# The order of VectorE's weight split and routing steps in the first expert layer of a decoder block

### What does this kernel compute?

```python
qp = (xt @ w_q).reshape(T, 8, 128)                       # 8 heads
s1 = einsum('thd,hnd->thn', qp[..., :64], sub_k1)        # scores of 128 row keys
s2 = einsum('thd,hnd->thn', qp[..., 64:], sub_k2)        # scores of 128 column keys
v1, i1 = top_k(s1, 16); v2, i2 = top_k(s2, 16)
cand = (v1[..., :, None] + v2[..., None, :]).reshape(T, 8, 256)
vals, flat = top_k(cand, 16)
experts = e1 * 128 + e2                                  # taken from i1, i2 by flat
gates = softmax(vals)
hid = gelu(einsum('cd,chkd->chk', xc, u_tab[experts]))   # first expert layer
out = einsum('chk,chkd->cd', gates * hid, v_tab[experts])
```

### What does the change do?

In every slot of `hidden`, VectorE does the low split of the unit three ahead first, and then the routing part and the table step of the slot; the scaling of a pair keeps its place at the end. The other engines' programs are the same.

```diff
             def hidden(i, routes=False, one=False, two=False):
                 for k in range(8):
+                    lo(i * 8 + (U0 + k + AHEAD), k + AHEAD)
                     if routes:
                         route(i * 2 + k // 4, k % 4)
                     if k < 5 and one:
@@ -1480,7 +1481,6 @@
                         if first and k == 0:
                             dve.wait_ge(rt_out, 2)
                         picks_hot(tb, k // 4, I_T2 - I_T1 if first else tb - 1)
-                    lo(i * 8 + (U0 + k + AHEAD), k + AHEAD)
                     if k % 2 == 1:
```

### What did one profiled run look like?

How to read it: one execution, slowest core, us unless ns; L and a number is a source line. 1 busy time by engine, 2 the same in 40 slices (tenths; PEclk the granted TensorE clock), 3 DMA queues, 4 the chain that set the end, 5 groups by cost and what they waited for, 6 DMA issues and landing times.

```text
span 2517.2 us, 38290 instructions
## 1 busy us (share of the span) xinstructions
PE 2448.6 (97%) x14430; PEld 2170.8 (86%) x14430; DVE 1502.1 (60%) x2035; ACT 1142.3 (45%) x1013; POOL 134.8 (5%) x151
## 2 busy tenths in 40 slices
PE   7999999999999889999999999999999999999997
PEld 6888888888877779999999999999988888888885
DVE  5535676565545443888998766664455555555453
ACT  5534655554544334545455544444343444333432
POOL 0012223000000000000000000000000000000000
PEclk9999999999999999999999999999999999999998
DMA  7755666444365444565656655556667666666762
GB/s 274 268 193 202 213 212 214 156 153 159 139 232 204 174 156 169 191 213 198 201 189 220 220 215 219 216 226 247 250 225 255 238 240 243 233 252 232 250 233 100
DMA packets 84668, 530.23 MB, mean 211 GB/s; under 512 B 9856, under 2 KB 10112, under 8 KB 30448
## 3 DMA queue, kind: packets, MB, share of 16 engines
q1 hardware_dynamic: 58464, 423.65, 47.2%
q0 software_dynamic: 14896, 59.12, 6.9%
q10 hardware_dynamic: 11232, 46.37, 4.6%
HBM read 480.87 MB, written 48.23 MB: 210 GB/s over the span
## 4 chain that ended last, share of the span: by engine, by line
PE 87%; DVE 6%; ACT 3%; issue 2%; DMA 2%; DVEq 0%; ACTq 0%; POOL 0%; SPq 0%; POOLq 0%
PE psum L1071 9%; PE psum L1072 9%; PE psum L1073 9%; PE psum L720 9%; PE psum L722 9%; PE psum L721 9%; PE psum L1020 8%; PE psum L1019 8%; PE psum L1021 8%; DVE w_lo L1118 2%; PE psum L1047 2%; ACT w_hi L402 2%; DMA w_raw<-in_w_units 1%; PE psum L854 1%; PE psum L975 1%
## 5 line engine op out<-in xcount | busy, mean ns | idle before, releaser
L1118 DVE TENSOR_TENSOR w_lo<-w_raw,w_hi 128x2048 fp32r<-128x2048 f32 x400 | 918.6, 2301 | 663.2 <-ACT w_hi L402 660.2
L402 ACT ACTIVATE w_hi<-w_raw 128x2048 fp32r<-128x2048 f32 x400 | 763.8, 1913 | 667.1 <-DMA w_raw<-in_w_units 480.7
L1019 PE MATMUL psum<-ynT_hi,w_hi 128*128 128x256 f32 x2048 | 581.2, 284 | 0.0
L1021 PE MATMUL psum<-ynT_lo,w_hi 128*128 128x256 f32 x2048 | 579.5, 283 | 0.0
L1020 PE MATMUL psum<-ynT_hi,w_lo 128*128 128x256 f32 x2048 | 579.5, 283 | 0.0
L1071 PE MATMUL psum<-w_hi,w_up 128*128 128x512 f32 x1024 | 399.7, 390 | 4.4 <-issue 4.4
L1072 PE MATMUL psum<-w_lo,w_up 128*128 128x512 f32 x1024 | 399.4, 390 | 0.0
L1073 PE MATMUL psum<-w_hi,w_low 128*128 128x512 f32 x1024 | 399.3, 390 | 0.0
L1020 PEld LDWEIGHTS psum<-ynT_hi,w_lo 128*128 128x128 f32 x2048 | 393.1, 192 | 0.0
L1019 PEld LDWEIGHTS psum<-ynT_hi,w_hi 128*128 128x128 f32 x2048 | 393.1, 192 | 0.0
L1021 PEld LDWEIGHTS psum<-ynT_lo,w_hi 128*128 128x128 f32 x2048 | 393.0, 192 | 0.0
(11 more groups left out here) (303 smaller groups left out, 2311.1 us busy)
## 6 DMA issues: line engine op xcount, KB each, us to landing
w_raw<-in_w_units SPq DMA_DIRECT2D x400, 1024.0 KB, 4.9
hid_scratch<-hst ACTq DMA_DIRECT2D x32, 512.0 KB, 5.8
h_in<-hid_scratch POOLq DMA_DIRECT2D x16, 1024.0 KB, 5.6
g_tab<-tab_scratch POOLq DMA_DIRECT2D x16, 1024.0 KB, 11.4
proj_scratch<-evac ACTq DMA_DIRECT2D x24, 512.0 KB, 4.7
tab_scratch<-gate_a ACTq DMA_DIRECT2D x10, 1024.0 KB, 4.6
tab_scratch<-gate_b ACTq DMA_DIRECT2D x6, 1024.0 KB, 3.9
x_nat<-in_x POOLq DMA_DIRECT2D x2, 2048.0 KB, 9.2
```

Source lines behind the costliest of these rows:

```text
L402: act.activation(w_hi[:, s % SPLIT, :], w_raw[:, s % RAW, :], ACT.Copy).then_inc(hi_done, 1)
L1019: pe.matmul(out, uh, h2T_hi[:, c, :], start=c == 0, stop=False, skip_group_check=True)
L1021: ins = pe.matmul(out, uh, h2T_lo[:, c, :], start=False, stop=c == KC - 1, skip_group_check=True)
L1118: dve.tensor_tensor(w_lo[:, s % SPLIT, :], w_raw[:, s % RAW, :], w_hi[:, s % SPLIT, :].bitcast(F32), ALU.subtract).then_inc(lo_done, 1)
```

### How long did it take before?

| | before |
|---|---|
| median of 3 runs | 2518.4 us (2516.32 to 2519.6) |
| the profiled execution: time, span | 2518.83 us, 2517.2 us |
| TensorE (PE) busy | 2448.6 us, 97% |
| VectorE (DVE) busy | 1502.1 us, 60% |
| ScalarE (ACT) busy | 1142.3 us, 45% |
| low split, L1118, 400 times | 918.6 us, 2301 ns each |
| its idle time behind `hi`, L402 | 660.2 us |
| first expert layer, first to last matmul start | 1002.6 to 1800.4 us |
| granted TensorE clock in 1002 to 1333 us | 1.00 |

### What did the forecast say?

TensorE bounds the first expert layer, VectorE next. Sixteen routes at 7.3 us add 117 us of VectorE waiting; less about 14 us of room and 7 us of table steps, about +96 us on 2518 gives 2614 us, range 2565 to 2645.

### Faster or slower?

The kernel now needs 5.5% more time.

With the change the kernel takes 2654.69 us (median of 4 runs, 2650.56 to 2658.47), before it took 2517.36 us in the same comparison: a ratio of 1.0548, 95% interval 1.0535 to 1.0561, 137 us slower. The profiled execution has a span of 2656.8 us.

The account below looks back on a forecast made before the run.

Parts of the forecast that it names:

- VectorE becomes the limit and TensorE waits: First expert layer, iterations with routing: VectorE replaces TensorE as the limit and TensorE waits, about +96 us.
- Each route gains two waits of 2.4 us behind the scalings and one of 2.5 us behind the exponential: Low splits of each four-slot route: VectorE waits 7.3 us more for high parts, 117 us over 16 routes.
- table steps that overlap the exponential give back 7 us in all: Where table steps overlap ScalarE's exponential, they take back about 7 us of the 117 us of added waiting.
- The first scaling's wait: Behind a route's first scaling: VectorE waits 2.4 us for ScalarE's gelu and next high part.
- The second scaling's: Behind a route's second scaling: the same VectorE wait for gelu and high part, also priced at 2.4 us.
- The exponential's: Ahead of split 3 of a route: VectorE waits 2.5 us for ScalarE's exponential and the high part after it.
- Iterations 0 to 3 lose 44 us and 4 to 7 lose 51: The forecast loss of about 96 us, divided between the first four and the next four iterations with routing.
- VectorE's room: VectorE's slack against TensorE, under 2 us per four slots in iterations 0 to 3; takes back about 14 us.
- The loss ends with the routing: The forecast sum counts waits in 16 routes only and adds nothing for iterations 8 to 13.
- A lead of three units is spent once, while the waits recur: Splits run three units, 17 us, ahead; this lead does not absorb the recurring waits, so the time does not stay at 2518 us.

### Why the prediction had the direction and the mechanism, and fell short in size

The forecast was 2614 us, a loss of 96 us, with a range of 2565 to 2645 us; the kernel took 2654.69 us against 2517.36 us, a loss of 137 us. Of the 41 us between them some 24 lie in a stage that the forecast left out and 16 in one term that it put too low.

**The main cause** is that VectorE, which has next to no room while it does the routing, now idles for ScalarE. Both engines work in program order. Before, routing or table steps stood between a scaling and the next low split, and ScalarE used that time for the gelu, the exponential or the table copy, and then for the high part that the split reads. With the split first, VectorE waits for all of that: its waits for high parts went from 90.1 to 270.6 us between the layer's first matmul and its last table. The proof is a kernel that kept VectorE's new order and only let ScalarE make each high part ahead of exponential, gelu and table copy: 2520.86 us, against 2520.33 us for the kernel before (ratio 1.0002, 0.9991 to 1.0014).

Point by point:

- *VectorE becomes the limit and TensorE waits.* Right. Between 1000 and 1550 us TensorE waited 51.4 us for table operands, 24.9 us for low parts and 9.5 us for routing results, where it had waited 2.2 us in all. In the other direction, VectorE's scalings waited 31.2 us for TensorE from the layer's first matmul to its last table before, and not at all after. Nor do the weight loads set the pace: in the same stretch ScalarE waited 75.7 us for them before and 22.3 us after.
- *Each route gains two waits of 2.4 us behind the scalings and one of 2.5 us behind the exponential; table steps that overlap the exponential give back 7 us in all.* The kinds were right. The first scaling's wait was 2.5 to 2.6 us, 40.5 us over 16 routes, where 38 were forecast. The second scaling's was the term mis-sized: 3.1 to 3.9 us, 54.5 us where 38 were forecast, as the second gelu of a route also issues its store before the high part, and the forecast had priced both scalings by a gelu without a store. The exponential's came to 32.8 us where 40 less 7 were forecast, which is luck: one wait was 2.3 us and not 2.5 (the row it was read from holds 0.21 us for a load), and only four routes have a table step in that place, which takes off about 1 us each.
- *Iterations 0 to 3 lose 44 us and 4 to 7 lose 51, as VectorE's room takes back 14 us in the former and the overlap 7 in the latter.* Measured by TensorE's marks, 49.8 and 61.1 us, 16 us more together, as much as the second scaling's wait was short of. The room was about as forecast: the waits of iterations 0 to 3 sum to 66.2 us and those of 4 to 7 to 61.6 us, so 16 and 0.5 us were taken back.
- *The loss ends with the routing.* This is the step that failed, by omission: the sum held 16 routes and nothing for iterations 8 to 13. There the table operands had stood between scaling and split, and ScalarE's table copy of 3.75 us stood between gelu and high part; with the split first VectorE waited 7.3 to 8.1 us in each of those 12 places. The rest of the layer lost 23.8 us, and with the old order kept in those iterations alone the kernel took 2629.90 us, 25 us less. VectorE's work is no limit there, at 196 us busy of 332; what sets the pace is that the two engines wait for each other in turn: from 1511 to 1843 us VectorE waited 135.9 us for high parts, and ScalarE 152.3 us for scalings.
- *A lead of three units is spent once, while the waits recur.* Right: the loss grew from 49.8 us after iteration 3 to 110.9 us after iteration 7.

The two kinds of wait in iterations 0 to 7 were also taken away singly. With only the high part moved ahead of the exponential the kernel took 2625.77 us, 29 us back, as the waits behind the exponential fell from 32.8 to 3.4 us. With only gelu, store and table copy moved behind the next high part, which also frees iterations 8 to 13, it took 2538.49 us, 116 us back.

The Trainium skill, page "PSUM — Partial Sum Buffer", section "Engine vs sequencer instructions", says that ScalarE's and VectorE's queues are strictly first in, first out. The trace agrees: in the changed kernel ScalarE idled 4.89 us until the scaling let the gelu start at 1312.20 us, and only behind gelu and store, at 1313.49 us, made the two high parts that come next in its program, the second without a further wait.

### What carries over to other kernels?

When two engines that work in program order hand data back and forth, a step that looks like filler may be covering the other engine's queue. Before moving it, write down for each wait what the producer still has to do ahead of the operand, and do so for every kind of iteration the edit touches, not only for the one it is named after. The cure can also lie on the other engine: let the producer make the operand that is awaited first, and do its own follow-up work behind it.

### What did the runs show of the hardware that was not expected?

TensorE's granted clock fell once its work had gaps. The kernel before held 1.00 from 1002 to 1703 us; the changed one, by stretches (length, busy us of PE, PEld, DVE, ACT and POOL, granted clock, DMA share, GB/s):

```profile
1007.00:1247.00 240.00, 201.54 (x1589) 199.10 (x1587) 155.50 (x357) 95.15 (x82) 0.00 (x0) 0.95 0.43 153
1247.00:1511.00 264.00, 211.93 (x1671) 211.17 (x1672) 183.62 (x436) 108.62 (x87) 0.00 (x0) 0.88 0.45 162
1511.00:1843.00 332.00, 314.06 (x2598) 312.02 (x2597) 196.27 (x285) 142.11 (x82) 0.00 (x0) 0.99 0.55 196
```

In the middle one TensorE had waited up to 13.8 us at a time for a table operand, and the mean over the stretch is 0.88, a mix of 2.4 and 1.2 GHz: the longest high-by-high matmul (L1019) took 561 ns, against a median of 283 ns, where the kernel before had none above 468 ns. The Trainium skill, page "TensorE: Matmul & The Clock Gate", section "What's actually happening", says that a clock gate passes half or all of the clock by how busy the engine has been; the rows agree. What the lower clock cost by itself was not measured: the kernel that lets ScalarE make each high part first removes the waits and the loss, but its clock is also back at 1.00 in the whole layer. Up to the last routing results TensorE was busy 413.5 us for what took 390.8 us before. The trace speaks for a consequence and not a cause: from 1007 to 1843 us VectorE's scalings never waited for TensorE and ScalarE's high parts once, 1.8 us, so no work of theirs was held up for long by slower matmuls.

ScalarE's table load for the exponential runs ahead of the data: in the changed kernel one began at 1331.62 us and took 1.28 us, and the exponential started only when VectorE had its values.

```profile
1331.62 1.28 ACT L619 ACT_TABLE_LOAD   x1
1337.29 0.31 ACT L619 ACTIVATE rexp<-vals,rst 128x16 f32<-128x16 f32 x1 [4.39 <-DVE rst L1421]
```

All 16 exponentials of the changed kernel waited for VectorE's values, 53.7 us in all. So there the load itself was not part of VectorE's wait for the exponential and the high part, which was 2.3 us and not 3.6. Where the values come early the load does count: with the split first in the odd slots only, a load ran from 1237.88 us behind a table copy, and the exponential started 0.01 us after the load's end.
